# Decoder step on one core: a cleared block multiplied while x loads, a later place for tables and memory rows, and differences of x on VectorE

## What was changed

TensorE multiplies a cleared block of 128 x 128 by itself 12 times into an otherwise idle bank, before its first product. GpSimd clears that block and no longer takes the differences of h; it goes straight to the half sums of the weights. VectorE takes the four differences after its sums of squares, and TensorE waits for them on VectorE's semaphore in pair 0. The tables sin and cos are issued behind the square of block 5, and the memory rows behind the last square, where all of them were issued ahead of the squares.

```diff
--- before.py
+++ after.py
@@ -334,8 +334,8 @@
 
 
     full_order = [("tile", 0), ("tile", 1), ("x1", 0)]
-    kept_order, made_order = [("x1", 0)], []
-    pool_order = [("t", n) for n in (T1, T2, T3, T4)] + [("s", 0, n) for n in range(4)] + [("mem", k) for k in range(1, KD)]
+    kept_order, made_order = [("x1", 0)], [("t", n) for n in (T1, T2, T3, T4)]
+    pool_order = [("idle",)] + [("s", 0, n) for n in range(4)] + [("mem", k) for k in range(1, KD)]
     for p in range(NPAIR):
         follows = [("x1", p + 1)] if p + 1 < NPAIR else []
         full_order += [("y", p), ("x2", p), ("z1", p), ("x3", p), ("z2", p)] + follows + [("x4", p)]
@@ -366,6 +366,7 @@
     chunk_in = [sem(f"proj_chunk{i}") for i in range(RING)]
     squared, summed, pool_made, sum_full = sem("squared"), sem("summed"), sem("proj_pool_made"), sem("sum_full")
     v_ready, log_ready, y_ready, sq_ready = sem("mean_ready"), sem("log_ready"), sem("root_ready"), sem("root_sq_ready")
+    idle, BEFORE_FIRST = m.oa[:, 0, 0:P], 12
     h_ready, x_root_ready = sem("h_ready"), sem("x_root_ready")
     col_full, col_ready = sem("col_full"), sem("col_ready")
     z_full, z_out = sem("z_full"), sem("z_out")
@@ -454,13 +455,6 @@
     m.store_tiles, m.store_values = store_tiles, store_values
 
     def on_pool(pool):
-        def turn(to, a, b, after=None):
-            pool.wait_ge(h_ready, 4 if to == T1 else KD)
-            pool.wait_ge(squared, 2 * (to + 1))
-            if after is not None:
-                pool.wait_ge(pool_made, pooled("t", after))
-            pool.tensor_tensor(turned[:, to], a, b, ALU.subtract).then_inc(pool_made, 1)
-
         def half_sums(p):
             a, b = in_pair(p)
             w11, w12 = (ring[:, a % RING, 4 * i:4 * i + 4, :].rearrange("p k n -> p (k n)") for i in range(2))
@@ -480,10 +474,7 @@
             pool.wait_ge(pool_made, pooled("s", p, S2))
             pool.tensor_tensor(half_sum[:, S4], w12, half_sum[:, S2], ALU.subtract).then_inc(pool_made, 1)
 
-        turn(T1, b12, b11)
-        turn(T2, b22, turned[:, T1], T1)
-        turn(T3, b22, b12)
-        turn(T4, b21, turned[:, T2], T2)
+        pool.memset(idle[:, :], 0.0).then_inc(pool_made, 1)
         half_sums(0)
         for k in range(1, KD):
             pool.wait_ge(squared, KD + 1 + k + 1)
@@ -496,18 +487,22 @@
 
     def on_act(act):
         act.dma_start(ring[:, 0], d["w_proj"][order[0]]).then_inc(chunk_in[0], 16)
-        for dst, name in ((m.ones, "ones"), (pick_head, "pick_head"), (sin, "sin"),
-                          (cos, "cos"), (m.ident, "ident"), (m.g_memh, "g_memh")):
-            act.dma_start(dst[:, :], d[name]).then_inc(const_in, 16)
+
+        def load(*what):
+            for dst, name in what:
+                act.dma_start(dst[:, :], d[name]).then_inc(const_in, 16)
+
+        load((m.ones, "ones"), (pick_head, "pick_head"), (m.ident, "ident"), (m.g_memh, "g_memh"))
         act.dma_start(g_heads, d["g_heads"].rearrange("p (a n) -> p a n", a=2)).then_inc(const_in, 16)
-        act.dma_start(mem[:, :, :], d["mem"]).then_inc(mem_in, 16)
-
         for k in range(KD):
             if k % 2 == 0:
                 act.wait_ge(x_in[k // 2], 16)
             if k >= 4:
                 act.wait_ge(summed, max(1, k - 4))
             act.activation(x_squares[:, k % 4, :], x[:, k, :], ACT.Square).then_inc(squared, 1)
+            if k == 5:
+                load((sin, "sin"), (cos, "cos"))
+        act.dma_start(mem[:, :, :], d["mem"]).then_inc(mem_in, 16)
 
         def logs(rs):
             for r in rs:
@@ -697,6 +692,8 @@
             for r in ROOTS.get(("pair", p), ()):
                 sums(r)
             pe.wait_ge(pool_made, pooled("s", p, S2))
+            if p == 0:
+                pe.wait_ge(summed, made("t", T2))
             pe.wait_ge(squared, kept("x1", p))
             part(p % 2, of_sum(S2), turned[:, T2], False)
             if p >= 1:
@@ -705,6 +702,8 @@
             if ("pair", p) in SQUARES:
                 square_sums(SQUARES["pair", p])
             pe.wait_ge(pool_made, pooled("s", p, S3))
+            if p == 0:
+                pe.wait_ge(summed, made("t", T3))
             pe.wait_ge(squared, kept("x2", p))
             part(p % 2, of_sum(S3), turned[:, T3], False)
             pe.wait_ge(pool_made, pooled("s", p, S4))
@@ -714,6 +713,8 @@
                 first_part(p + 1)
             pe.wait_ge(chunk_in[b % RING], 16 * (b // RING + 1))
             pe.wait_ge(squared, kept("x3", p))
+            if p == 0:
+                pe.wait_ge(summed, made("t", T4))
             part(p % 2, of_ring(b, 4), turned[:, T4], False)
 
         def columns():
@@ -767,6 +768,12 @@
                         sums_between()
             last.then_inc(val_full, 1)
 
+        def start_clock():
+            pe.wait_ge(pool_made, pooled("idle"))
+            for _ in range(BEFORE_FIRST):
+                pe.matmul(ps[:, 7, 0:P], idle[:, :], idle[:, :], start=True, stop=True)
+
+        start_clock()
         for kind, n in WORK:
             if kind == "pair":
                 pair(n)
@@ -887,6 +894,11 @@
                 dve.wait_ge(summed, k - 1)
             a = x_squares[:, 0, :] if k == 1 else x_sum[:, :]
             dve.tensor_tensor(x_sum[:, :], a, x_squares[:, k % 4, :], ALU.add).then_inc(summed, 1)
+        dve.wait_ge(h_ready, KD)
+        for to, a, b in ((T1, b12, b11), (T2, b22, turned[:, T1]), (T3, b22, b12), (T4, b21, turned[:, T2])):
+            if to in (T2, T4):
+                dve.wait_ge(summed, made("t", T1 if to == T2 else T2))
+            dve.tensor_tensor(turned[:, to], a, b, ALU.subtract).then_inc(summed, 1)
         dve.wait_ge(const_in, 16 * 7)
         for w in WORK:
             if w[0] == "pair":
```

## The computation

```python
def rmsnorm(x, g):
    xf = x.astype(jnp.float32)
    y = xf * lax.rsqrt(jnp.mean(xf * xf, -1, keepdims=True) + EPS)
    return (y * g.astype(jnp.float32)).astype(x.dtype)

def project(h, pos, W):
    z = h @ W['w_in']                       # D_MODEL = 1024
    ...                                     # split into heads
    qa = rope(rmsnorm(heads(qa, A_HEADS, HEAD_DIM), W['g_qa']), pos)
    ...

def mem_kv(mem, W):
    kv = (rmsnorm(mem, W['g_mem']) @ W['w_mkv']).reshape(N, M, 2, MEM_HEADS, MEM_HEAD_DIM)
    return jnp.stack([rmsnorm(kv[:, :, 0], W['g_mk']), kv[:, :, 1]], 2)
```

## Where the time went without the edit

| | us |
|---|---|
| median of 3 runs | 1222.42 |
| lowest, highest | 1221.84, 1228.75 |
| profiled execution, its own time | 1221.99 |
| its span | 1220.2 |
| PE busy | 1198.5 (98%) |
| VectorE busy | 694.7 (57%) |
| GpSimd busy | 277.6 (23%) |

### Profiler output for the unedited kernel

How to read it: one execution, slowest core, us unless ns; L and a number is a source line. 1 busy time by engine, 2 the same in 40 slices (tenths; PEclk the granted TensorE clock), 3 DMA queues, 4 the chain that set the end, 5 groups by cost and what they waited for, 6 DMA issues and landing times.

```text
span 1220.2 us, 19593 instructions
## 1 busy us (share of the span) xinstructions
PE 1198.5 (98%) x6814; PEld 949.3 (78%) x6814; DVE 694.7 (57%) x1525; ACT 326.2 (27%) x737; POOL 277.6 (23%) x445
## 2 busy tenths in 40 slices
PE   7999999999999999999999999999999999999999
PEld 6887656888888766666888885888888888888887
DVE  6856363777576250150487614378777888863331
ACT  3422522445455321021231135222121211210000
POOL 5542002444445332332520200311100100100000
PEclk9999999999999999999999999999999999999999
DMA  6532475333324799896605510212222222402240
GB/s 235 191 140 71 144 260 192 103 92 94 103 84 163 260 368 329 278 364 240 235 9 219 230 52 19 69 69 87 71 85 87 86 80 76 164 6 90 95 164 18
DMA packets 83635, 174.58 MB, mean 143 GB/s; under 512 B 11377, under 2 KB 49074, under 8 KB 82642
## 3 DMA queue, kind: packets, MB, share of 16 engines
q1 hardware_dynamic: 67810, 123.79, 29.9%
q10 hardware_dynamic: 11568, 39.06, 8.7%
q0 software_dynamic: 4160, 10.49, 2.6%
HBM read 163.21 MB, written 10.09 MB: 142 GB/s over the span
## 4 chain that ended last, share of the span: by engine, by line
PE 90%; DVE 6%; ACT 1%; issue 1%; DMA 1%; SPq 0%; POOL 0%; ACTq 0%; DVEq 0%; POOLq 0%
PE ps L3012 20%; PE ps L3049 12%; PE ps L1903 10%; PE ps L671 7%; PE ps L1352 6%; PE ps L2718 5%; PE ps L2731 4%; PE ps L2819 4%; PE ps L764 3%; PE ps L1284 2%; PE ps L1270 2%; PE ps L1256 2%; PE ps L2872 1%; PE ps L663 1%; PE ps L2009 1%
## 5 line engine op out<-in xcount | busy, mean ns | idle before, releaser
L3012 PE MATMUL ps<-arena 128*128 128x272 f32 x1120 | 257.1, 392 | 0.5 <-DVE arena L3381 0.5
L3012 PEld LDWEIGHTS ps<-arena 128*128 128x128 f32 x1120 | 212.7, 190 | 44.8 <-DVE arena L3381 1.0
L1903 PE MATMUL ps<-arena 128*128 128x272 f32 x512 | 122.7, 395 | 0.6 <-PE ps L2009 0.6
L3049 PE MATMUL ps<-arena 128*128 128x272 f32 x528 | 121.8, 392 | 0.0
L3049 PEld LDWEIGHTS ps<-arena 128*128 128x128 f32 x528 | 100.3, 190 | 20.7
L1903 PEld LDWEIGHTS ps<-arena 128*128 128x128 f32 x512 | 95.3, 190 | 26.4 <-issue 8.3
L1352 PE MATMUL ps<-arena 128*128 128x128 f32 (+1 forms) x768 | 92.2, 276 | 0.0
L671 PE MATMUL ps<-arena 128*128 128x272 f32 x392 | 91.5, 394 | 0.3 <-ACT arena L550 0.3
L1352 PEld LDWEIGHTS ps<-arena 128*128 128x128 f32 x768 | 88.6, 192 | 0.2
L671 PEld LDWEIGHTS ps<-arena 128*128 128x128 f32 x392 | 74.1, 190 | 17.0 <-issue 1.3
L2666 ACT ACTIVATE arena<-arena 128x560 f32<-128x560 f32 x44 | 35.3, 848 | 158.9 <-DVE arena L3396 152.1
(11 more groups left out here) (397 smaller groups left out, 1843.5 us busy)
## 6 DMA issues: line engine op xcount, KB each, us to landing
arena<-in_w_close SPq DMA_DIRECT2D x68, 512.0 KB, 3.4
arena<-in_pages_cmp SPq DMA_DIRECT2D x128, 128.0 KB, 2.1
arena<-in_past_va ACTq DMA_DIRECT2D x6, 2048.0 KB, 12.8
arena<-in_w_down SPq DMA_DIRECT2D x16, 704.0 KB, 6.4
arena<-in_past_ka ACTq DMA_DIRECT2D x6, 1792.0 KB, 11.7
arena<-in_w_close ACTq DMA_DIRECT2D x16, 512.0 KB, 7.2
arena<-in_w_proj SPq DMA_DIRECT2D x15, 512.0 KB, 3.8
arena<-in_pages_ks SPq DMA_DIRECT2D x96, 64.0 KB, 3.1
```

Of the source, the lines that this page charges most:

```text
L1903: last_one = pe.matmul(ps[:, gate_bank(q), 0:HALF], ring[:, n % CLOSE_RING, k * P:(k + 1) * P], m.h[:, k, half * HALF:(half + 1) * HALF], ...
L3012: last = pe.matmul(ps[:, bank(f, i), 0:HALF], w[:, k * P:(k + 1) * P], halved[:, rhs, k, :], start=(k == 0), stop=(k == 3))
L3049: last = pe.matmul(ps[:, down_bank(i, j), 0:HALF], w[:, k * P:(k + 1) * P], rhs[:, k, :], start=(k == 0), stop=(k == KH - 1))
```

## On the chip

New time over old: 0.9945, so faster.

| | before | after |
|---|---|---|
| median, 7 runs each | 1222.58 us | 1217.32 us |
| lowest, highest | 1221.6, 1228.75 | 1215.63, 1217.52 |
| span of the profiled execution | 1220.2 us | 1215.5 us |

The ratio after to before is 0.9945, 95% interval 0.9928 to 0.9962: 0.55% faster. The forecast was 1219.0 us; the gain is 5.3 us, where 3.4 were forecast.

A forecast was written before the change was run, and what follows sets the result against it. TensorE was taken to bound the kernel, 98% of the span. Starting near 6.2, plus 18.9 us of products and 0.4 of waits, pair 0's second product comes at 25.5 instead of 28.96: 1222.4 - 3.4 = 1219.0 us, range 1216.2 to 1222.6.

The forecast's parts named there:

- the change acts on the first 30 us alone: Whole kernel: the gain is only the earlier start of pair 0's products, 28.96 to about 25.5 us, worth 3.4 us.
- GpSimd's hold on VectorE: First 30 us: VectorE's sums, 13.45 to 27.4, each wait out a GpSimd difference, 2.85 us against 0.74 without one.
- Sums and differences on VectorE: First 30 us: 7 sums of 0.7 and 4 differences of about 1.3 make 10 us, plus some 3 us against GpSimd.
- TensorE's clock: First 64 products: begin at half pace, 17.25 us instead of 14.4; the multiplied cleared block should remove most of 2.8 us.
- The start of TensorE: First product: starts near 6.2 instead of 6.61 us; with x ahead of tables and memory rows, 0.5 to 1 us.
- Carried to the end: After the first 30 us: the shift at pair 0 should last to the end, because everything behind is again PE.
- The strongest way to slower: First stage: VectorE's differences and GpSimd's half sums delay each other, T2 near 31, memory rows late for squares; 1225 us.

## Afterwards

### Why the prediction was wrong: its sum lacked the largest term

The change made the kernel 5.3 us faster, 1222.58 to 1217.32 us (ratio 0.9945, 0.9928 to 0.9962). The prediction gave 1219.0 us, within 1%, from 3.4 us gained in the first 30 us. The time lies in its range and within 1%, but the largest single term of the gain, 2.68 us at 494 us, was not in the sum, and the gain in the first 30 us was 2.6 us.

**The main cause, missed: a pause of 2.68 us at 494 us went away.** In the sample stage, behind a burst of 128 small matrix instructions in 3.7 us, TensorE stopped in the middle of eight equal instructions, waiting for nothing that the profile shows, while a 16 KB packet of its program came through full DMA engines. The 48 instructions (12 products, which are 24 matrix instructions and 24 weight loads) that the change puts in front move the edges of these blocks, and the packet comes 0.66 us ahead of the burst instead of 3.87 us behind its start. With 12 products of one column in front of the old kernel, hardly any work, the pause was gone and the kernel took 1219.18 us against 1222.1. With 64 of them, 256 instructions, about one block, the pause was back at the same instruction and the time was 1223.24 us against 1221.9. With the new kernel's products taken out it was back as well, and the profiled execution took 1221.23 us (the median of six was 1225.55, as four of them had a mean granted clock below 1.0). In the three kernels with the pause TensorE went on 2.31 to 2.36 us after the start of this packet, and had begun 492 to 510 instructions since the start of the last one, where the average between two is 259, semaphore instructions counted. The step of the prediction that failed is "the change acts on the first 30 us alone", which put everything behind at nothing: it holds for data and semaphores, not for the place of later instructions in the program. The Trainium skill, in "Runtime: NRT & Kernel Launch", section "Instruction fetch mechanics", says that an engine's instruction memory is refilled "in 16 KiB blocks (256 instructions)" and that crossing a boundary is "mostly hidden". The block size agrees with this trace (54 packets, 0.88 MB, 252 matrix instructions and weight loads each); the cost was not hidden at this one edge. Why this packet comes so late was not settled. It starts at full DMA load (mean 402 GB/s in 493.5 to 495 us), where in the new kernel it starts at 57 GB/s; that it waited among the transfers is argued, not shown.

**GpSimd's hold on VectorE: right, the price of VectorE's new work too low.** The prediction put the head's delay on VectorE's seven sums, which wait out GpSimd's differences: in the kernel before a sum beside one took 2.85 us, a sum without one 0.74. They took 13.89 us, and take 8.53 with the differences on VectorE. With the differences alone put back on GpSimd, the sums took 13.92 us, TensorE went on at 29.05 instead of 26.38 us, and the kernel took 1219.17 us. Sums and differences on VectorE were forecast at 13 us and took 15.1 (12.77 to 27.86), which cost nothing, as TensorE did not wait for them.

**TensorE's clock: mechanism right, worth too high.** The prediction saw half pace in the first products and expected most of 2.8 us from ending it. The granted clock reads 1.00 throughout, but the first products lasted 790 ns and the later ones 392, so the engine began at the lower level (1.2 GHz) after 6.6 us without a product. With the cleared block multiplied from 1.14 us on, the longest was 497 ns. The Trainium skill, in "TensorE: Matmul & The Clock Gate", Part 1, section "What's actually happening", names 1.2 GHz as the level of an idle array; the durations agree. But the clock was worth 1.5 us at pair 0 and about 1 us at the end (with the new kernel's products cut to one column each, 27.90 us there and 1218.27 us in all), and it was worth nothing at the head by itself: the old kernel with the full products went on at 29.02 us, against 28.99 without. The two remedies are not two terms of a sum. The clock alone gave 0; the differences on VectorE with the new order of the loads gave 0.8 to 1.1 us without it (28.20 with no products in front, 27.90 with one-column ones, against 28.99); together they gave 2.6 us.

**The start of TensorE: wrong.** The prediction had it start near 6.2 us, since tables and memory rows no longer compete with x. It started at 6.82, 0.2 later than before: the first quarter of x came no earlier. Only the last came earlier, 9.1 us after an issue at 2.78 where it had been 9.7. The later start is 0.6 us of the 0.9 by which pair 0's second product came late (26.38 and not 25.5); the products before it took 19.56 us where 19.3 were forecast. So the head gave 2.6 us and not 3.4. The order of the loads was not tried by itself.

**Carried to the end: nearly.** Of the 2.6 us, 0.5 were given back in pair 1, where TensorE waited 0.25 us for a copy of ScalarE near 50 us. 2.2 to 2.3 us then stood until 486 us. With the pause 5.0 were gained, and 0.3 were lost again near 590 us, where TensorE waited 0.23 us for weights. That leaves 4.7 us between the two spans. A head gain of 2.3 alone would have given about 1220.3 us; the forecast of 1219.0 came close by luck: a term that was too large stood in for one that was missing.

The strongest way to slower, that the differences would collide with GpSimd's half sums, did not come true: the differences ended at 27.86 us instead of holding the second of them until 31, and TensorE did not wait for them.

### What to carry to other kernels

Look at the trace for places where the engine idles behind "issue" in the middle of equal instructions, above all behind bursts of tiny instructions under full DMA: here such a wait was removed and brought back by edits to the program 480 us ahead of it. So when a change adds or removes instructions, compare the same marks in both traces to the end, and test a small gain with as many idle instructions before it is put down to the idea. And when two causes bound the same moment, price them together: one remedy alone can be worth nothing.

### What the runs showed of the hardware

- One block load was worth 2.68 us of TensorE (2.07 with 256 instructions added), always after the same third instruction of eight, in three kernels; in the five with 48 instructions more it was 0. TensorE went on 2.3 us after the load's packet started, each time.
- In the kernels with the pause, executions at a mean granted clock of 0.997 or 0.998 turned up, 1224.1 to 1230.86 us long: 5 of 38 of the kernel before in the two series of experiments, 4 of 6 of the kernel without the products, 2 of 10 with 64 one-column products. In those without the pause there were none in 39. That the stop sometimes lets the clock fall is a guess that fits; no profile of such an execution was taken.
- Between 250 and 260 us two kernels (the differences back on GpSimd, and one-column products in the new kernel) gained 1.0 and 0.8 us on the kernel before, the kernel after 0.1, without a change there. TensorE waited 1.2 us for VectorE and ScalarE there in the kernel before, 0 and 0.4 us in these two. What shortened the waits was not settled. Part of it was lost again by 600 us, and the rest makes both medians lower than their heads alone would.
